# Two PSUM banks for one sum: residual stages and the second block's gate/up projections

**Profile.** The page is one execution under the profiler, slowest core; times in us unless marked ns, Lnnn a source line. Parts: engine busy times, 40 slices in busy tenths (PEclk is TensorE's granted clock), DMA queues, the critical chain, the costliest instruction groups (busy, mean ns, idle before and its releaser), DMA issues. The chain is left out here.

```text
span 3452.2 us, 49601 instructions
## 1 busy us (share of the span) xinstructions
PE 3307.5 (96%) x20432; PEld 2652.1 (77%) x20432; DVE 1771.3 (51%) x2736; ACT 1203.1 (35%) x2054; POOL 445.2 (13%) x477
## 2 busy tenths in 40 slices
PE   6999999999999999999999999999999998899998
PEld 4887778788888787776887867667888777578886
DVE  5874657654132456655323357654443385744433
ACT  3214762321131222753223333353332332532322
POOL 0211111000000021114500133120000022200000
PEclk9999999999999999999999999999999999999999
DMA  6420013354122122012222321012223220022232
GB/s 243 147 99 18 2 50 141 129 188 141 62 68 68 55 86 68 2 50 89 97 92 94 102 84 58 26 43 92 96 94 104 98 86 3 31 98 92 96 100 80
DMA packets 78265, 290.66 MB, mean 84 GB/s; under 512 B 8672, under 2 KB 9056, under 8 KB 77280
## 3 DMA queue, kind: packets, MB, share of 16 engines
q1 hardware_dynamic: 78048, 287.55, 24.5%
HBM read 285.42 MB, written 2.10 MB: 83 GB/s over the span
## 5 line engine op out<-in xcount | busy, mean ns | idle before, releaser
L459 DVE TENSOR_TENSOR w_low<-ring,w_high 128x1024 fp32r<-128x1024 f32 x418 | 526.7, 1260 | 1351.8 <-ACT w_high L456 1351.2
L494 PE MATMUL ps<-arena_r,w_high 128*128 128x512 f32 x3568 | 1142.1, 385 | 11.1 <-PEq L1517 9.2
L456 ACT ACTIVATE w_high<-ring 128x1024 fp32r<-128x1024 f32 x418 | 442.9, 1060 | 1517.9 <-PE ps L494 1508.8
L494 PEld LDWEIGHTS ps<-arena_r,w_high 128*128 128x128 f32 x3568 | 646.1, 188 | 163.7 <-issue 16.7
L494 PE MATMUL ps<-low,w_high 128*128 128x512 f32 (+1 forms) x2448 | 764.7, 361 | 0.0
L494 PE MATMUL ps<-high,w_high 128*128 128x512 f32 x2368 | 737.0, 362 | 15.0 <-DVE low L992 7.0
L494 PE MATMUL ps<-high,w_low 128*128 128x512 f32 x2368 | 730.7, 359 | 0.0
L494 PE MATMUL ps<-arena_r,w_low 128*128 128x512 f32 (+1 forms) x1456 | 545.6, 387 | 0.0
L494 PEld LDWEIGHTS ps<-low,w_high 128*128 128x128 f32 x2448 | 411.7, 189 | 74.8 <-issue 1.1
L494 PEld LDWEIGHTS ps<-high,w_high 128*128 128x128 f32 x2368 | 395.2, 188 | 95.8 <-issue 12.0
L494 PEld LDWEIGHTS ps<-high,w_low 128*128 128x128 f32 x2368 | 395.0, 188 | 70.3
(11 more groups left out here) (353 smaller groups left out, 2905.8 us busy)
## 6 DMA issues: line engine op xcount, KB each, us to landing
ring<-in_weights SPq DMA_DIRECT2D x428, 512.0 KB, 3.3
arena<-in_ada_rows SPq DMA_DIRECT2D x80, 512.0 KB, 3.9
arena<-in_ada SPq DMA_DIRECT2D x16, 512.0 KB, 15.5
arena<-in_cond_rows SPq DMA_DIRECT2D x3, 1024.0 KB, 5.8
xL<-in_x SPq DMA_DIRECT2D x1, 2048.0 KB, 10.9
out<-xL SPq DMA_DIRECT2D x4, 512.0 KB, 2.7
low_f<-in_low_rank SPq DMA_DIRECT2D x3, 512.0 KB, 4.2
const<-in_const SPq DMA_DIRECT2D x1, 1104.0 KB, 5.4
```

Of the source, the lines that this page charges most:

```text
L456: act.activation(w_high[:, slot, :], ring[:, place, :], ACT.Copy).then_inc(unit_high.sem, 1)
L459: dve.tensor_tensor(w_low[:, slot, :], ring[:, place, :], w_high[:, slot, :].bitcast(F32), ALU.subtract).then_inc(unit_free.sem, 1)
L494: mm = pe.matmul(bank(4 * (t % 2) + 2 * p + s, width), w, g.split[k][s][x], start=(n == 0 and m == 0), stop=(n == len(part) - 1 and m == 2))
```

**Timings so far.**

- median of 3 runs: 3452.6 us (3451.89 to 3452.65)
- span of the profiled execution: 3452.2 us
- PE busy: 3307.5 us, 96%
- PE weight loads busy: 2652.1 us, 77%
- DVE busy: 1771.3 us, 51%
- ACT busy: 1203.1 us, 35%
- POOL busy: 445.2 us, 13%

**Reference program.**

```python
x = x + gt1 * merge_branches(...)                  # first block: "out", then "down"
x = x + gt2 * swiglu(h2, w_gate, w_up, w_down)

h = h + mix @ w_out[l]                             # second block
hn = rms_norm_2(h, ffn_norm[l])
gu = hn @ w_gate_up[l]
h = h + (jax.nn.silu(gu[..., :D_FF_2]) * gu[..., D_FF_2:]) @ w_down[l]
```

**Change tried.** Stages whose eviction sets `two_sums` and that have only the 512 tokens write their products by turns into two neighbouring banks (two sums, each begun by its own first product), and the eviction adds both. This holds for the residual stages of the first block's second layer and of the second block, and for gate and up of the second block. The residual eviction gets a second fused multiply-add; the gate/up eviction becomes two copies, two additions and two multiplications instead of two multiplications. Since tile 1's up sum now also uses bank 7, its first product waits for tile 0's eviction in stages with a late norm.

```diff
--- before.py
+++ after.py
@@ -485,11 +485,20 @@
                 v = g.first + t * g.units + unit
                 if not any(q[0] == unit for q in part[:n]):
                     pe.wait_ge(unit_free.sem, t * g.units + (stream["used"] + g.first + unit + 1))
+                if g.two_sums and late and (t, p, n) == (1, 1, 0):
+
+                    pe.wait_ge(left_v.sem, left_v.at(1))
                 if t <= g.paired and g.first == 0 and not g.made:
                     pe.wait_ge(low_ready.sem, low_ready.at(k + 1))
                 slot = (stream["split"] + v) % SPLIT
                 hi_w, lo_w = (w[:, slot, kt * P:kt * P + P] for w in (w_high, w_low))
                 for m, (w, x) in enumerate(((hi_w, 1), (hi_w, 2), (lo_w, 1))):
+                    if g.two_sums:
+
+                        turn = 3 * n + m
+                        mm = pe.matmul(bank(4 * (t % 2) + 2 * p + turn % 2), w, g.split[k][0][x],
+                                       start=(turn < 2), stop=(turn >= 3 * len(part) - 2))
+                        continue
                     for s, width in g.segs:
                         mm = pe.matmul(bank(4 * (t % 2) + 2 * p + s, width), w, g.split[k][s][x],
                                        start=(n == 0 and m == 0), stop=(n == len(part) - 1 and m == 2))
@@ -1167,6 +1176,7 @@
                 self.first = self.last = self.norm_next = False
                 for g in gemms:
                     g.made, g.own = made, 0 if made else len(g.split)
+                    g.two_sums = evict.two_sums and len(g.segs) == 1
                 first = 0
                 for g in gemms:
                     g.first, g.total, g.turns = first, self.total, 0
@@ -1311,6 +1321,8 @@
 
 
             third_unit, gpsimd = False, None
+
+            two_sums = False
 
             def scalar(self, act, g, t, c):
                 pass
@@ -1788,6 +1800,8 @@
         class Residual(Evict):
 
 
+            two_sums = True
+
             def __init__(self, gate, later=None):
                 self.gate, self.later = gate, later
 
@@ -1805,6 +1819,9 @@
                     x = (xL, xC)[s][:, t, :]
                     gate = 1.0 if self.gate is None else mod[:, self.gate + t, s:s + 1]
                     ins = dve.scalar_tensor_tensor(x, bank(4 * (c % 2) + s, w), gate, x, ALU.mult, ALU.add)
+                    if g.two_sums:
+                        chain_v.link(dve, ins)
+                        ins = dve.scalar_tensor_tensor(x, bank(4 * (c % 2) + 1), gate, x, ALU.mult, ALU.add)
                 ins.then_inc(left_v.sem, 1)
                 if self.later and t:
                     self.later.low(dve, t - 1, g.own)
@@ -1827,6 +1844,7 @@
             def __init__(self, halves, after, scaled=False):
                 self.halves, self.after, self.scaled = halves, after, scaled
                 self.third_unit = after < KF
+                self.two_sums = scaled
 
             def high(self, act, k):
                 for src, hi, lo in self.halves[k]:
@@ -1858,8 +1876,14 @@
             def vector(self, dve, g, t, c):
                 if self.scaled:
                     wait_tile(dve, g, t)
-                    dve.tensor_tensor(tmp[:, c % 2, 0:S], bank(4 * (c % 2)), inv_rms[:, :], ALU.mult).then_inc(gate_scaled.sem, 1)
-                    dve.tensor_tensor(hidL[:, t, :], bank(4 * (c % 2) + 2), inv_rms[:, :], ALU.mult).then_inc(left_v.sem, 1)
+                    gate, up = tmp[:, c % 2, 0:S], hidL[:, t, :]
+                    b = 4 * (c % 2)
+                    dve.tensor_copy(gate, bank(b))
+                    chain_v.link(dve, dve.tensor_copy(up, bank(b + 2)))
+                    dve.tensor_tensor(gate, gate, bank(b + 1), ALU.add)
+                    chain_v.link(dve, dve.tensor_tensor(up, up, bank(b + 3), ALU.add))
+                    dve.tensor_tensor(gate, gate, inv_rms[:, :], ALU.mult).then_inc(gate_scaled.sem, 1)
+                    dve.tensor_tensor(up, up, inv_rms[:, :], ALU.mult).then_inc(left_v.sem, 1)
                     if t:
                         self.low(dve, g, t - 1)
                     dve.wait_ge(silu_out.sem, silu_out.at(t + 1))
```

**Estimate beforehand.** TensorE was taken to bound the kernel. 27.8 us gained on the products less 10 us of added waits made 18 us off; a little less was taken, 3437 us, range 3418 to 3462.

**Effect.** The edit hardly moved the run time (+0.37%).

The changed kernel takes 3464.34 us (median of 5 runs, 3463.51 to 3465.17), the kernel before in the same series 3452.6 us. The ratio is 1.0037, 95% interval 1.0026 to 1.0047: 11.7 us slower, where 3437 us was forecast and 3462 us was the upper end of the range.

What follows compares the result with a forecast made beforehand.

Steps and rivals of the forecast that it cites:

- 6.5 ns a product put down to the bank: All changed products: turns between two banks bring back 6.5 ns on each of 4272, 27.8 us.
- strongest rival: Changed products: overhead goes mostly with columns, nothing comes back, waits alone give 3462 us; slower by over 0.2%: 0.21.
- The costs: Added VectorE operations nearly all hide; 5 us show at residual stage ends and 5 us in gate/up, 10 us.
- the ends of residual stages: Seven residual stages: the next stage or norm waits for the last tile, about 0.7 us each, 5 us.
- the gate/up waits: First gate/up tiles, second-block stages: tile 1's up half waits for tile 0's eviction, 2.3 us, twice, 5 us.
- VectorE's slack: VectorE has slack in every tile, so nearly all added operations of 0.68 to 0.75 us hide.

**Why the prediction was wrong.**

**The main cause.** The change makes the kernel 11.7 us slower because it buys nothing and pays. TensorE starts a 512-column product every 233.3 ns whether successive products go into one PSUM bank or by turns into two; what is left is longer evictions where TensorE waits for them. With the products by turns and the evictions of before, which leave out half of every sum, the kernel took 3451.95 us beside 3451.67. With the products back in one bank and the longer evictions and the extra wait kept it took 3465.98 us, all of the loss.

**The step that failed: 6.5 ns a product put down to the bank.** The forecast took the overhead over the columns at 2.4 GHz as a fixed price for each product: 19.5 ns in one bank, 13.0 in a stage where 512 columns go into one bank and 256 into the next; the difference times 4272 products made 27.8 us. But the two stages differ in width as well as in the bank. Read by columns, one bank's 233.3 ns for 512 makes 350.0 for 768, and the pair took 346.7: only 3.3 ns were there to explain at all. The forecast named this reading as its strongest rival, with 3462 us (measured: 3464.3), and gave slower a chance of 0.21. Two runs settle it. With the context's columns put into the tokens' bank the pair still took 346.7 ns from start to start (1156 products in 200 us before, after and in that run), so the lower figure never came from the bank. With products halved to 256 columns in one bank, 344 products' worth of columns went through in 80 us against 345: a doubled count of products cost nothing, so there is no fixed price of 13 to 20 ns to be saved.

**The terms that held.** The costs were put at 10 us, half at the ends of residual stages and half in the gate/up waits, and the product starts show 5.5 and 6.3. For the ends of residual stages 0.7 us each was said and 0.69 to 0.78 found at five of them; there are six such stages and not seven, and the sixth, the first block's out stage before a full norm, lost 1.90 us, part of it in a stretch at the lower clock. For the wait in the second gate/up tile 2.3 us was said, and 2.39 found in layer 0; in layer 1 it was 3.92, because the granted clock read 0.51 (the lower level, 1.2 GHz) for 3.4 us right after it. With that tile's up sum kept in one bank, so that the wait falls away, both steps shrink to 0.45 us (the kernel's time, 3461.18 us, is by its interval not clear of the changed kernel's). The wait was also longer than the second bank asks for: it is for tile 0's whole eviction, while the norm's last use of bank 7 was over some 2 us before TensorE came to it. A wait for the norm alone was not run.

**VectorE's slack** was there as said: 148 us of added work cost nothing inside a stage, and only its last tile, or a tile that TensorE must wait for, showed.

**What stays open.** Why a pair of 512 and 256 columns takes 3.3 ns less than 768 columns at the even pace, and why 512 fp32r columns take 233.3 ns and not the 213.3 that the forecast counted at 2.4 GHz. Why the clock fell after one of two idle stretches of 2.15 us and not after the other is open too. The Trainium skill, "TensorE: Matmul & The Clock Gate", section "Wait — 56ns, not 53.3ns?", gives a fixed cost of about 2.5 ns per product, 215.7 ns for 512 columns. The traces here, of fp32r products, don't agree: 233.3 ns, and no price per product when their number was doubled.

**What to carry to other kernels.**

Before a price per instruction is read off two stages, look for everything in which they differ; here width and bank changed together, and a run that changed one alone (the context's columns in the tokens' bank) would have shown in advance that the 6.5 ns were not the bank's. Splitting a sum over two PSUM banks was worth nothing here, where the pitch of the products goes with their columns, while the added eviction was paid at every end of a residual stage, and most of all where TensorE was made to wait for a whole eviction. A wait for a bank is better put on the last operation that uses the bank than on a later one; what that would have saved here was not run.

**What the runs showed of the hardware that was not expected.**

A product of 256 columns in fp32r started the next one after 116.7 ns and one of 512 after 233.3 ns, both in one bank, each with its own weight load: the weight loads were busy for 79.46 of 80 us without holding up the products.

One idle stretch of 2.15 us on TensorE can cost more than its length. After it the granted clock stayed at the upper level in one layer (15 products in the next 3.4 us) and read 0.51 in the other (9 products), which made a loss of 2.39 us one of 3.92. With the products back in one bank and the wait kept, the same two places did the same (14 and 9 products). Elsewhere it differs from trace to trace: in the 3.4 us from 1187.6 us on the granted clock read 0.50 in the changed kernel's trace and 1.00 in the trace before.
